# Four small reorderings in a three-layer block: first transposes, latent query copies, RG-LRU on ScalarE and VectorE, last rows in pieces

**Profiler page.** One profiled execution on the slowest core, in us unless ns is written; L12 is line 12 of the kernel. 1 busy time (PEld: TensorE's weight loads), 2 busy tenths in 40 slices (PEclk: granted clock), 3 DMA queues, 4 the chain that ended last, 5 costly groups with the idle time before them and its releaser, 6 DMA issues.

```text
span 970.8 us, 12991 instructions
## 1 busy us (share of the span) xinstructions
PE 961.3 (99%) x5242; PEld 831.5 (86%) x5242; DVE 704.1 (73%) x743; ACT 493.0 (51%) x594; POOL 67.6 (7%) x85
## 2 busy tenths in 40 slices
PE   9999999999999999999999999999999999999997
PEld 8888888888888888898888888888899788888886
DVE  5666657777776676978886866687688968667673
ACT  6667556554543355555444544454369745334342
POOL 1400000002000001016400000000000000000000
PEclk9999999999999999999999999999999999999999
DMA  8574324656555552743235665575344647555531
GB/s 324 190 260 165 138 87 152 217 173 249 220 182 214 202 209 107 274 160 131 87 119 207 216 209 182 186 285 179 108 161 138 223 156 256 181 207 176 194 110 44
DMA packets 28143, 176.74 MB, mean 182 GB/s; under 512 B 3498, under 2 KB 4531, under 8 KB 8499
## 3 DMA queue, kind: packets, MB, share of 16 engines
q1 hardware_dynamic: 27923, 175.83, 51.6%
q10 hardware_dynamic: 160, 0.07, 0.0%
HBM read 174.84 MB, written 1.05 MB: 181 GB/s over the span
## 4 chain that ended last, share of the span: by engine, by line
PE 89%; ACT 4%; DVE 4%; issue 2%; DMA 1%; POOL 0%; POOLq 0%; DVEq 0%; ACTq 0%; SPq 0%
PE ps L1821 22%; PE ps L1791 15%; PE ps L1793 15%; PE ps L1792 15%; PE ps L1824 11%; PE ps L1868 2%; DVE wL L1115 1%; DMA raw<-w_stream 1%; ACT wH L611 1%; PE ps L2257 1%; PE ps L2003 1%; DVE FF L1687 1%; PE ps L2013 1%; PE ps L1895 1%; PE ps L1829 0%
## 5 line engine op out<-in xcount | busy, mean ns | idle before, releaser
L1115 DVE TENSOR_TENSOR wL<-raw,wH 128x2048 fp32r<-128x2048 f32 (+2 forms) x155 | 344.0, 2227 | 83.7 <-ACT wH L611 83.5
L611 ACT ACTIVATE wH<-raw 128x2048 fp32r<-128x2048 f32 (+2 forms) x155 | 286.9, 1858 | 108.1 <-PE ps L1824 59.4
L1821 PE MATMUL ps<-aHL,wH 128*128 128x512 f32 x944 | 235.9, 392 | 0.0
L1821 PEld LDWEIGHTS ps<-aHL,wH 128*128 128x128 f32 x944 | 171.5, 189 | 31.9
L1791 PE MATMUL ps<-wL,RR 128*128 128x512 f32 (+1 forms) x384 | 150.3, 391 | 2.0 <-DVE RR L1127 2.0
L1792 PE MATMUL ps<-wH,RR 128*128 128x512 f32 (+1 forms) x384 | 149.1, 388 | 0.0
L1793 PE MATMUL ps<-wH,RR 128*128 128x512 f32 (+1 forms) x384 | 148.9, 388 | 0.0
L1824 PEld LDWEIGHTS ps<-aHL,wL 128*128 128x128 f32 x944 | 128.8, 190 | 9.2
L1824 PE MATMUL ps<-aHL,wL 128*128 128x256 f32 x944 | 131.6, 282 | 0.0
L1791 PE MATMUL ps<-wL,aHL 128*128 128x512 f32 (+2 forms) x296 | 119.0, 402 | 0.2 <-ACT xn L625 0.2
L1793 PE MATMUL ps<-wH,aHL 128*128 128x512 f32 (+2 forms) x296 | 113.9, 385 | 0.0
(11 more groups left out here) (276 smaller groups left out, 1102.5 us busy)
## 6 DMA issues: line engine op xcount, KB each, us to landing
raw<-w_stream SPq DMA_DIRECT2D x152, 1024.0 KB, 4.9
raw<-w_stream SPq DMA_DIRECT2D x6, 512.0 KB, 3.8
FF<-rows_in SPq DMA_DIRECT2D x5, 512.0 KB, 7.2
raw<-w_stream SPq DMA_DIRECT2D x4, 576.0 KB, 5.2
bc<-rows_in SPq DMA_DIRECT2D x4, 512.0 KB, 8.0
xr<-x_in SPq DMA_DIRECT2D x2, 512.0 KB, 4.3
xn<-rows_in SPq DMA_DIRECT2D x1, 1024.0 KB, 4.5
out<-xn SPq DMA_DIRECT2D x4, 256.0 KB, 2.2
```

Source lines behind the costliest of these rows:

```text
L611: e.activation(weight_slot(i)[0][:, 0:wd], raw[:, slot, 0:wd], ACT.Copy).then_inc(hi, 1)
L1115: e.tensor_tensor(l[:, 0:wd], raw[:, slot, 0:wd], h[:, 0:wd].bitcast(F32), ALU.subtract).then_inc(lo, 1)
L1821: e.matmul(ps[:, b, :], h[:, cs[k]], aHL[:, k].rearrange("p i t -> p (i t)"), start=k == 0, stop=False)
```

**Starting point.**

| | us |
|---|---|
| median of three runs | 973.4 |
| the profiled execution's own time | 972.55 |
| its span | 970.8 |
| TensorE busy | 961.3 (99%) |
| VectorE busy | 704.1 (73%) |
| ScalarE busy | 493.0 (51%) |
| TensorE busy in 10 us from 760 (RG-LRU) | 8.82 |
| TensorE busy in 11 us from 960 (the end) | 4.76 |
| the warm-up matmul between the first transposes (two records from 5.32) | 0.39 |
| the gain matmul behind it (from 5.63) | 0.38 |
| ScalarE's table load ahead of the square root of block 3 (from 758.46) | 1.28 |

**Task.**

```python
def reference(x, positions, ...):          # x: (1, 256, 1024), float32
    x = first_block(x, ...)                # MoBA and MLA attention, gates, relu^2 MLP
    return second_block(x, ...)            # HGRN2 + SwiGLU, RG-LRU + SwiGLU, final rmsnorm

# MLA queries of first_block
q = (_rms_norm(c_q, g_q_norm[l]) @ w_uq[l]).reshape(B, S, 8, 96)      # c_q: (1, 256, 384)

# RG-LRU of second_block, uc: the convolved input
r = sigmoid(einsum(ub, wa) + ba);  ig = sigmoid(einsum(ub, wx) + bx)
log_a = -8.0 * r * softplus(-lam)
a = exp(log_a)
b_in = sqrt(-expm1(2.0 * log_a)) * (ig * uc)
hs = scan of (a, b_in) over the sequence;  mix = (hs * gelu(y)) @ w_out

def swiglu(h, w_in, w_out):
    gate, up = split(h @ w_in, 2)
    return (silu(gate) * up) @ w_out       # 2816 hidden columns

# the end
x = x + swiglu(rmsnorm(x, norm_ffn[1]), ffn_w_in[1], ffn_w_out[1])
return rmsnorm(x, norm_final)
```

**Modification.**

- Start: the transposes of the first tile's second half stand where one warm-up on zeros stood, ahead of the matmul that turns the gain.
- Latent queries: the copies of `lq0` and `lq1` on ScalarE no longer stand behind the weight halves 15 (and the turned MoBA queries); VectorE turns its positions ahead of weight 16.
- Gated MLP: in layer 0 the first sigmoid stands ahead of a weight half that it followed; VectorE's order follows.
- RG-LRU: the decays of blocks 2 and 3 go from VectorE to ScalarE, the GELUs of blocks 2 and 3 stand ahead of the square root of block 3, and the low half of block 2 is made inside the scan of block 3.
- Last rows: tile 1's second column half is finished in two pieces of 256 columns in banks of their own, scaled in pieces of 256, 384 and 384 columns, and stored in three, the last issued by ScalarE.

```diff
@@ copies, ScalarE
+            split(14)
             for n in range(2):
-                split(14 + n)
                 e.wait_ge(half, HALF[f"lq{n}"])
                 if n == 0:
-                    e.wait_ge(flip_hi, FLIP["mk", 1, 0])
+                    e.wait_ge(flip, FLIP["mk", 1, 0])
                 copy(xn[:, 0, 384 * n:384 * n + 384], 2 * n, 384)
                 e.wait_ge(used, at["a", "w_uq", 384 * n, 384, 0, 3] + 1)
                 copy(xn[:, 1, 384 * n:384 * n + 384], 2 * n + 1, 384)
+                queries_turned(n)
+            split(15)
             split(16)
@@ gated MLP, ScalarE and VectorE
                     if j == 0:
-                        split(glu_lead(layer, 1) + 4 - layer)
+                        split(glu_lead(layer, 1) + 3)
                         e.wait_ge(turn, TURN[stage_name, 1])
                         e.activation(s, ps[:, 0:2, 0:256], ACT.Sigmoid).then_inc(glu_sig, 1)
+                        split(glu_lead(layer, 1) + 4 - layer)
@@ RG-LRU, ScalarE
+            def lru_decay(n):
+                e.wait_ge(fade, n + 1)
+                e.activation(RG[n], RG[n], ACT.Copy, scale=-1.0, bias=1.0).then_inc(decay_act, 1)
...
             lru_root(2)
+            lru_decay(2)
             split(127)
...
             lru_gate(3)
+            lru_hidden(0)
             lru_tanh(3)
-            lru_hidden(0)
             lru_exp(3)
             split(129)
             lru_hidden(1)
             split(130)
-            lru_root(3)
             lru_gelu(2)
             lru_gelu(3)
+            lru_root(3)
             lru_hidden(2)
+            lru_decay(3)
@@ RG-LRU, VectorE
                 linked(e.tensor_tensor(VV[n], VV[n], IG[n], ALU.mult))
+                beside()
                 settle()
-                e.wait_ge(decay, n + 1)
+                if n < 2:
+                    e.wait_ge(decay, n + 1)
+                else:
+                    e.wait_ge(decay_act, n - 1)
...
-            lru_decay(2)
...
-            lru_decay(3)
             lru_hidden(1)
             split(130)
             lru_out(2)
-            lru_scan(3)
-            lru_hidden(2)
+            lru_scan(3, lambda: lru_hidden(2))
             lru_out(3)
@@ start, TensorE
             turn_first(0, 0)
-            warm_up(1)
+            turn_first(0, 1)
             e.wait_ge(gain_in, 16)
             e.matmul(ps[:, 7, 0:8], gain_rows, ident[0:8, 0:8], start=True, stop=True).then_inc(gain_out, 1)
-            turn_first(0, 1)
@@ last rows, TensorE
-            rest = gated_mlp(1, "ffn1")
-            rest(lambda: None)
+            gated_mlp(1, "ffn1")
+            for j in range(7, 9):
+                d_part(held(d_at("ffn_out1", j)), 1, hid[j % 4], 0, False, False).then_inc(used, 1)
...
+            final_part(ps[:, 2, :], 9, 0, 512, False, False)
+            final_part(ps[:, 2, :], 10, 0, 512, False, True).then_inc(final_cols, 1)
+            final_part(ps[:, 3, :], 9, 512, 1024, False, True).then_inc(final_cols, 1)
+            for n, (a, b) in list(enumerate(FINAL_COLS))[1:]:
+                final_part(ps[:, 4 + n, 0:b - a], 10, a, b, True, True).then_inc(final_cols, 1)
@@ last rows, VectorE (FINAL_COLS = (0, 512), (512, 768), (768, 1024); FINAL_CUT = 0, 256, 640, 1024)
+                e.wait_ge(final_cols, 2)
+                linked(e.tensor_tensor(half_row(xr, 1, 1), ps[:, 3, :], half_row(xr, 1, 1), ALU.add))
+                settle()
+                for n, (a, b) in list(enumerate(FINAL_COLS))[1:]:
+                    e.wait_ge(final_cols, n + 2)
+                    e.tensor_tensor(xr[:, 1, a:b], ps[:, 4 + n, 0:b - a], xr[:, 1, a:b], ALU.add).then_inc(resid, 1)
+                    if n == 2:
+                        e.wait_ge(squared, SQUARE["final", 1, 1])
+                        linked(e.tensor_scalar(final_sum, sum_sq["final", 1, 0], sum_sq["final", 1, 1], EPS, ALU.add, ALU.add))
+                    final_gain(1, n, a, b)
+                settle()
+                e.wait_ge(squared, SQUARE["final", 1, 2])
+                e.tensor_scalar(power["final", 1], sum_sq["final", 1, 2], final_sum, None, ALU.add).then_inc(meaned, 1)
@@ last rows, ScalarE
+            y = xn[:, 1, FINAL_CUT[2]:1024]
+            e.wait_ge(final_in, 5)
+            e.activation(y, y, ACT.Copy, scale=power["final", 1]).then_inc(final_act, 1)
+            e.wait_ge(final_act, 2)
+            e.dma_start(out_d[128:256, FINAL_CUT[2]:1024], y).then_inc(out_done, 16)
```

More of the change, by code:

```diff
@@ L163, in program @@
     keys = [key for key in norm_order((0,), (1,)) if key[2] == 0 or key[0].startswith("post") or key[0] in WHOLE_SQUARES]
-    SQUARE = numbered(*keys[0:2], ("mix", 1, 1), *LAT, *keys[2:])
+    SQUARE = numbered(*keys[0:2], ("mix", 1, 1), *LAT, *keys[2:], ("final", 1, 2))
     GAINED = numbered(*[("mix", t, g) for t in (0, 1) for g in (0, 1)])
@@ L180, in program @@
                     *[(k, t) for k in ("ffn0", "mix1", "ffn1") for t in (0, 1)])
-    RESID = numbered(*[(s, t, c) for s in STAGES + ("final",) for t in (0, 1) for c in (0, 1)])
+    RESID = numbered(*[(s, t, c) for s in STAGES + ("final",) for t in (0, 1) for c in (0, 1)], ("final", 1, 2))
+    FINAL_COLS, FINAL_CUT = ((0, 512), (512, 768), (768, 1024)), (0, 256, 640, 1024)
     POST = numbered(*[(s, t, c) for s in ("pre_mlp", "mix0") for t in (0, 1) for c in (0, 1)])
@@ L248, in program @@
         flip, half, turn = sem("flip"), sem("half"), sem("turn")
-        first_cols = sem("first_cols")
+        first_cols, final_cols = sem("first_cols"), sem("final_cols")
         flip_hi, flip_lo, copied, k_copied = sem("flip_hi"), sem("flip_lo"), sem("copied"), sem("k_copied")
@@ L282, in program @@
             sem(n) for n in ("y_gelu", "conv", "u_hi", "u_lo", "gate_sig", "gate_x"))
-        conv_in, tanh_in, exp_in, root_in, fade, decay, scan_out, h_hi, h_lo = (
-            sem(n) for n in ("conv_in", "tanh_in", "exp_in", "root_in", "fade", "decay", "scan_out", "h_hi", "h_lo"))
+        conv_in, tanh_in, exp_in, root_in, fade, decay, decay_act, scan_out, h_hi, h_lo = (
+            sem(n) for n in ("conv_in", "tanh_in", "exp_in", "root_in", "fade", "decay", "decay_act", "scan_out", "h_hi", "h_lo"))
         act = (aH, aL)
@@ L292, in stats @@
             return st[:, stat[0] - n:stat[0]]
-        sum_sq = {key: stats(1) for key in LAT + norm_order((0,), (1,))}
+        sum_sq = {key: stats(1) for key in LAT + norm_order((0,), (1,)) + [("final", 1, 2)]}
+        final_sum = stats(1)
         power = {key: stats(8 if key[0] == "heads" else 1) for key in POWER}
@@ L490, in _ @@
             load(len(chunks))
[L491 to L499, removed]
+            for c in range(2):
+                if c == 0:
+                    e.wait_ge(normed, NORM["final", 0])
+                else:
+                    e.wait_ge(final_act, 1)
+                e.dma_start(out_d[0:128, 512 * c:512 * c + 512], xn[:, 0, 512 * c:512 * c + 512]).then_inc(out_done, 16)
+            for n in range(2):
+                c = slice(FINAL_CUT[n], FINAL_CUT[n + 1])
+                e.wait_ge(normed, NORM["final", 1] + n)
+                e.dma_start(out_d[128:256, c], xn[:, 1, c]).then_inc(out_done, 16)
+            e.wait_ge(out_done, 80)
         @block.gpsimd
@@ L704, in _, with queries_turned @@
             copy(vb[:, 1, :], 3, 512)
-            for t in range(2):
+            def queries_turned(t):
                 e.wait_ge(flip, FLIP["mq", t, 0])
@@ L1066, in _ @@
             split(126)
+            lru_tanh(1)
             lru_split(3)
             lru_gate(2)
-            lru_tanh(1)
             lru_tanh(2)
@@ L1098, in _ @@
             split(164)
[L1099 to L1103, removed]
+            stage_norm("final", None, 0, no_wait)
+            e.wait_ge(powered, POWER["final", 0])
+            e.wait_ge(final_in, 2)
+            e.activation(xn[:, 0, 512:1024], xn[:, 0, 512:1024], ACT.Copy, scale=power["final", 0]).then_inc(final_act, 1)
+            for n, (a, b) in enumerate(FINAL_COLS):
+                e.wait_ge(resid, RESID["final", 1, n])
+                square(("final", 1, n), square_out[:, a:b], xr[:, 1, a:b])
+            e.wait_ge(powered, POWER["final", 1])
+            y = xn[:, 1, FINAL_CUT[2]:1024]
[3 more added lines that the diff above has]
+            e.dma_start(out_d[128:256, FINAL_CUT[2]:1024], y).then_inc(out_done, 16)
         @block.vector
@@ L1164, in norm_rows, with final_gain, final_first @@
                                        ALU.mult, ALU.mult).then_inc(normed, 1)
-            def final_rows(t):
+            def final_gain(t, n, a, b):
+                e.wait_ge(resid, RESID["final", t, n])
+                e.tensor_tensor(xn[:, t, a:b], xr[:, t, a:b], bc[:, a:b], ALU.mult).then_inc(final_in, 1)
+            def final_first():
                 for c in range(2):
                     if c == 0:
-                        e.wait_ge(first_cols, FIRST["final", t])
-                    elif t == 0:
+                        e.wait_ge(first_cols, FIRST["final", 0])
```

(48 more changed lines are left out.)

**Estimate beforehand.** TensorE, busy 99% of the span, was taken as the bound, so only its waits and the tail could shrink. Latent queries 0.2, RG-LRU 0.2 and tail 0.5 made 0.9 us off 973.4: 972.5 us, range 971.3 to 973.7.

**Outcome.** New time over old: 0.9982, so close to no change.

The changed kernel took 971.24 us, the median of 20 runs (lowest 970.78), against 973.23 us for the kernel before (20 runs, lowest 972.67). Three of these 40 runs were slow ones (1056.54, 1609.69 and 1368.83 us), which the medians hold and the ratio leaves out. The ratio is 0.9982, with a 95% interval of 0.9976 to 0.9988: a small gain, clear of noise, of some 1.2 to 2.3 us.

What follows compares the result with a forecast made beforehand.

Steps and rivals of the forecast that it cites:

- the earlier sigmoid: Gated MLP of layer 0: no wait of TensorE was said to end on it, so it was counted as nothing.
- Latent queries: Latent query copies: TensorE's one wait for a copy in a tile may go, counted as 0.2 us.
- RG-LRU: RG-LRU stage: the third block's 0.78 us wait goes, most returns as a longer fourth wait; 0.2 us net.
- The last rows: Tail behind the last matmul: smaller pieces save 0.65 us, shorter matmuls add about 0.15; 0.5 us net.
- The start: Kernel start: 0.2 us warm-up goes, but first weight matmuls' release starts some 0.3 us later; counted as nothing.
- The way to slower: RG-LRU stage: two more decays on ScalarE delay root and fourth block by over 1 us, giving 974.2 us.

**Why the prediction was right in its direction and about half in its size.**

It forecast 972.5 us, 0.9 us under the 973.4 of its three runs before, in a range of 971.3 to 973.7. Measured were 971.24 us against 973.23 in runs side by side: by the medians 1.99 us less, by the ratio 0.9982 some 1.8 us. The ratio on 973.4 gives 971.7 us, inside the range; the bare median lies just past its low end.

**The main cause, counted as nothing.** The main cause of the gain is that the first sigmoid of layer 0's gated MLP no longer stands behind the split of a weight that is still in flight: 1.18 us of a total of 2.1. The prediction held that no wait of TensorE ends on the earlier sigmoid. That step failed, and it is most of the miss. The list of waits had three waits for a low half, 2.0 us together; the prediction placed only the two in the RG-LRU stage, 0.78 and 0.40 us, and let the third, 0.83 us at 535.6 us, stand. It ended on the first hidden block of that gated MLP. ScalarE and VectorE first split a weight that landed at 528.5 us, and only behind it made the gate's product and the block's low half. With the sigmoid alone ahead of that weight (and VectorE's order to match) the low half began 2.6 us sooner, TensorE's wait was gone, and the time was 972.2 us against 973.15 (ratio 0.999, 0.9981 to 0.9999). With everything but the sigmoid the wait was 1.16 us again. Over eight profiles the stretch of the program that holds it took 192.84 us with the new order and 194.02 us with the old. In the six with the old order the wait grew and shrank with the landing of the weight.

**Latent queries, right in kind, half in size.** Forecast was 0.2 us, the wait for a copy that the list shows. It went, but with this part alone its stretch got 0.5 us shorter (0.42 on the average of all profiles). The idle time beside a row is less than what the stall costs: matmuls of 512 columns come 0.23 us apart, but a row lasts 0.39 us, and 0.47 to 0.50 us behind a wait, so the row that ends before a stall and the one that ends it hide about 0.25 us of it between them. The stall in the gated MLP shows the same with a number of its own: its stretch less the wait was 193.05 to 193.09 us in six profiles, and 192.84 where there was no wait, so 0.23 us were hidden.

**RG-LRU, right in size, wrong in its account.** The forecast was that the third block's wait of 0.78 us goes and most of it comes back in the fourth block's, since the last root and its table load come later behind the GELUs: 0.2 us net. Measured was 0.26. But the waits of the list did not shrink at all: 0.78 and 0.40 us became one of 1.23. And the fourth block did not come later. Its first matmul starts 68.49 us behind the first transposes near 701 us and 68.72 before, so it came 0.23 us sooner, and about that is what the stretch gained. Its wait grew because TensorE, no longer held up at the third block, was there earlier. With the root put back in front of the GELUs the block came at 68.58 us, its wait was 1.34 us and the stretch 0.1 us longer: the order that the prediction counted as a cost is a small gain. That the size came out is in part luck.

Where the 0.23 us come from can be read off the rows: the first of ScalarE's two table loads starts 57.18 us behind those transposes and 57.38 before, the last scan follows the load by 4.36 us and by 4.48 before, and what stands behind the scan takes 0.1 us more. Which of the moves starts the load sooner was not tried. Two loads of 1.28 us, two GELUs and a root stand ahead of the scan in either order, since VectorE needs the GELU for the product ahead of the scan and the root for the scan; behind it stands the split of a weight, 2.20 us. No run took a load or that split out of the chain, so that these two bound the fourth block is read from the chain and not shown by a run.

The Trainium skill, "ScalarE: Activation LUTs", section "What ACT_TABLE_LOAD costs", gives about 1283 ns for a load, and the rows agree. It adds some 1380 ns of drain for every switch to another set; here the loads stand 0.02 us behind the activation before them and the next activation starts 1.29 us after a load's start (757.69 to 758.98), so by the measurement such a switch costs 1.3 us.

**The last rows, right in kind, half in size.** The forecast had 0.65 us less behind the last matmul and 0.15 us more in shorter matmuls, 0.5 us net. Measured were 0.52 us less and 0.23 more, some 0.3 net, and 0.24 by the stretch up to the end. The additions took 0.42 us on 256 columns where 0.40 was estimated, the multiply 0.62 on 384 where 0.59 was, and the square until the mean 0.61 us where 0.50 was. The end of the span lies 2.9 us behind the last multiply before and after.

**The start, counted as nothing, cost about 0.1 us.** With that part alone the time was 973.18 us against 973.15, so the whole time shows nothing. The rows show a little: TensorE then waits 0.14 us ahead of the first weight matmul, and its first matmul of 512 columns came at 23.85 us, against 23.76 in a profile of the old order with much the same pace.

**The way to slower** (decays on ScalarE delay the fourth block by over 1 us, 974.2 us) didn't come: with the decays there the block came 0.23 us sooner and the stretch was 0.26 us shorter.

**What to carry to other kernels.**

When a list of waits says "2.0 us, three times", place all three on the timeline before pricing a change: where one engine is 99% busy, each of its few waits is a separate small prize, and the one left out was the largest here. Where an engine goes through its program in a fixed order, try the work whose input is ready ahead of the conversion of a transfer that is still in flight; here that was worth 1.18 us, and the delay of the transfer then ran beside the work instead of in front of it. A wait that moves to the next block is not yet a loss: count when the block comes, not how long TensorE waits for it. Measure a gain of a few tenths of a microsecond by the distance between the same two rows in several profiles, not by whole times, whose intervals here were as wide as the gain.

**What the runs showed of the hardware that was not expected.**

TensorE's pace at the start differs between executions, and the clock windows of the profile hide it. The warm-up rows of 128 columns start 0.21 us apart, and from some point on the rows start 0.11 us apart. That point is where the trace's first record of the granted clock, of 1.00, begins: 4.49 us in the kernel before, 5.66 us in the changed kernel, 6.21 us with the sigmoid alone, and 5.11 to 6.78 us in the other five. TensorE had been busy from 0.97 us on, but for a break of 0.24 us at most ahead of the transposes. Before that record the trace holds none, and the windows print 1.00 all the same (window, length, TensorE busy and rows, granted clock, DMA share, GB/s), first with the sigmoid alone, then in the kernel before:

```profile
5.00:5.80 0.80, 0.80 (x5) 1.00 0.99 398
```

```profile
5.00:5.80 0.80, 0.80 (x8) 1.00 1.04 419
```

The same 0.8 us holds five rows in one and eight in the other. So the rows say that TensorE ran at the lower of its two levels up to that point; a 1.00 from this part of the span says nothing, and the rows' own pace has to be read. The Trainium skill, "TensorE: Matmul & The Clock Gate", Part 1, has the array at either 1.2 or 2.4 GHz and says that the point of the first change varies from run to run: the ratio of two in the rows' pace agrees, and so does the variation.

It moves the rest of the program. Where the clock rose at 4.49 and 5.11 us, the first matmul of 512 columns came at 23.03 and 23.20 us; where it rose between 5.66 and 6.78 us, it came at 23.76 to 24.06 us. The landing of the first rows varies too, so that the first transposes begin at 4.83 to 5.21 us. From the first transpose to the first weight matmul it was 2.49 to 3.25 us in five executions with the old order. The first profile of the kernel before had an early rise, so a comparison of its span with that of the changed kernel hides about 0.7 us of the change.

The stall for a weight in flight also varies: with the old order of the sigmoid TensorE's row showed 0.61 to 1.31 us in six profiles. Why the weight landed 0.7 us sooner in one than in another is not shown.
